# The last two tiles of a macaron layer on eight cores: kept down weights, and the last tile finished in three token blocks

### What is the reference?

```python
def swiglu_ffn(x, w_gu, w_down):
    gate, up = jnp.split(x @ w_gu, 2, axis=-1)
    return (jax.nn.silu(gate) * up) @ w_down          # 1024 -> 2 x 2816 -> 1024
def reference(x, ...):
    x = x + 0.5 * swiglu_ffn(rms_norm(x, ffn1_norm_g), ffn1_w_gu, ffn1_w_down)
    x = x + hybrid_mixer(rms_norm(x, mix_norm_g), ...)
    x = x + 0.5 * swiglu_ffn(rms_norm(x, ffn2_norm_g), ffn2_w_gu, ffn2_w_down)
    return rms_norm(x, final_norm_g)
```

### What was edited?

All eight down pieces of the second FFN stay on chip for the last two tiles: the first four in the ring's slots, which are not released, the other four (`keep`) in the unused third tile of `xT` and in the memory of the mixer's ring, which becomes one tensor. Tile 14 is done as before (`first`). Tile 15 is done in blocks of 256, 128 and 128 tokens (`block`). For each chunk of a block the squares are summed over the channels by a matmul with a matrix of ones (`add`), which the next slot issues ahead of its own matmuls. After the last chunk a block is normed and stored in two transfers (`done`); in the last block `add` and `done` follow in the same slot.

```diff
--- before.py
+++ after.py
@@ -264,7 +264,8 @@
         bif = sb("bif", [128, 8], F32)
         bv = sb("bv", [128, 512], BF16)
         fslot = [sb(f"fslot{i}", [128, SLOTW], BF16) for i in range(NF)]
-        mslot = [sb(f"mslot{i}", [128, 2048], BF16) for i in range(NM)]
+        mring = sb("mring", [128, NM * 2048], BF16)
+        mslot = [mring[:, i * 2048:(i + 1) * 2048] for i in range(NM)]
         ps = es.enter_context(nc.psum_tensor("ps", [128, 4096], F32))
         psb = ps[:, :].bitcast(BF16)
 
@@ -408,7 +409,8 @@
         F1SEQ = list(range(P_GU1, P_GU1 + 22)) + list(range(P_DN1, P_DN1 + 8))
         F2SEQ = list(range(P_GU2, P_GU2 + 22)) + list(range(P_DN2, P_DN2 + 8))
         MSEQ = [P_QK, P_O, P_QK + 1, P_O + 1, P_QK + 2, P_QK + 3, P_V, P_V + 1, P_U, P_G, P_U + 1] + list(range(P_G + 1, P_GU2))
-        fseq = F1SEQ * (NT - 1) + F2SEQ * 2 + F2SEQ * (NT // 2 - 1) + list(range(P_DN2, P_DN2 + KC))
+        fseq = F1SEQ * (NT - 1) + F2SEQ * 2 + F2SEQ * (NT // 2 - 1)
+        fseq = fseq[:-4]
         BGSEQ = [k for k in MSEQ if k not in converted] + F2SEQ
         ch_bg = [P.dma_chan(f"bg{q}") for q in range(2)]
         bg = {"n": 0}
@@ -582,6 +584,8 @@
             defer(s0 + KC + 1, norm.stats)
 
         ch_out = [P.dma_chan(f"out{q}") for q in range(8)]
+        ch_end = [P.dma_chan(f"end{q}") for q in range(6)]
+        ch_keep = [P.dma_chan(f"keep{q}") for q in range(4)]
         ch_sp = [P.dma_chan(f"spill{q}") for q in range(6)]
         ch_re = [P.dma_chan(f"back{q}") for q in range(4)]
 
@@ -637,17 +641,75 @@
                         defer(2, norms[h].stats)
                         finish(norms[h], t + h, h, 3, 4, 2)
 
-            def one_down(h, j):
-                down(P_DN2, h, j, norms[h], hd=hd[h])
+            slots = [lambda j=j: pair_up(j) for j in range(NFC)]
+            if not final:
+                return slots + [lambda j=j: pair_down(j) for j in range(KC)]
+
+
+
+            n0 = len(fseq) - 4
+            old = xT[:, 2, :, :].rearrange("p k t -> p (k t)").bitcast(BF16)
+            keep = [old[:, q * SLOTW:(q + 1) * SLOTW] for q in range(2)] + [mring[:, q * SLOTW:(q + 1) * SLOTW] for q in range(2)]
+
+            def load_kept():
+                for q, dst in enumerate(keep):
+                    k = P_DN2 + 4 + q
+                    dma("sp", ch_keep[q], dst, scr_d[k][:, 0:SLOTW], reads=[("scr", k, k + 1)], writes=[dst])
+            slots[NFC - 8] = lambda f=slots[NFC - 8]: [f(), load_kept()]
+
+            def first(j):
+                w = FR.at(n0 + j, P_DN2 + j) if j < 4 else keep[j - 4]
+                b = fbank()
+                for k in range(NFC):
+                    mm(PS(b), w[:, k * 128:(k + 1) * 128], HIDA(k), k == 0, k == NFC - 1)
+                x = xT[:, 0, j, :]
+                stt(x, PS(b), 0.5, x, ALU.mult, ALU.add)
+                defer(1, norms[0].square)
                 if j == KC - 1:
-                    defer(2, norms[h].stats)
-                    finish(norms[h], t + h, h, 3, 4 if h else 2, 1 if h else 2)
-
-            slots = [lambda j=j: pair_up(j) for j in range(NFC)]
-            if final:
-                slots += [lambda h=h, j=j: one_down(h, j) for h in range(2) for j in range(KC)]
-            else:
-                slots += [lambda j=j: pair_down(j) for j in range(KC)]
+                    defer(2, norms[0].stats)
+                    finish(norms[0], t, 0, 3, 2, 2)
+
+            state = {}
+
+            def block(lo, hi, j, ch):
+                w = FR.at(n0 + j, P_DN2 + j) if j < 4 else keep[j - 4]
+                nt = hi - lo
+                b = fbank()
+                for k in range(NFC):
+                    mm(PS(b, 0, nt), w[:, k * 128:(k + 1) * 128], G(k, lo, hi), k == 0, k == NFC - 1)
+                x = xT[:, 1, j, lo:hi]
+                stt(x, PS(b, 0, nt), 0.5, x, ALU.mult, ALU.add)
+                if j == 0:
+                    state[lo] = mbank()
+                s = state[lo]
+                q = sqt[:, turn("sq", 3), 0:nt]
+                act(q, x, AF.Square)
+
+                def add():
+                    mm(PS(s, 0, nt), onesb, q, j == 0, j == KC - 1)
+
+                def done():
+                    r = rs[:, 1, lo:hi]
+                    act(r, PS(s, 0, nt), AF.Ln, bias=EPS, scale=1.0 / D)
+                    act(r, r, AF.Exp, scale=-0.5)
+                    for m in range(2):
+                        for k in range(4 * m, 4 * m + 4):
+                            y = xT[:, 1, k, lo:hi]
+                            stt(y, y, pcol(GF + k), r, ALU.mult, ALU.mult)
+                        src = xT[:, 1, 4 * m:4 * m + 4, lo:hi]
+                        dst = out_d[t + 1].rearrange("p (k t) -> p k t", k=KC)[:, 4 * m:4 * m + 4, lo:hi]
+                        dma("sp", ch_end[2 * ch + m], dst, src, reads=[src])
+                if j < KC - 1:
+                    defer(1, add)
+                elif hi < T:
+                    defer(1, lambda: [add(), done()])
+                else:
+                    add()
+                    done()
+
+            slots += [lambda j=j: first(j) for j in range(KC)]
+            for ch, (lo, hi) in enumerate(((0, 256), (256, 384), (384, 512))):
+                slots += [lambda j=j, lo=lo, hi=hi, ch=ch: block(lo, hi, j, ch) for j in range(KC)]
             return slots
```

### What did one profiled run look like?

How to read it: one execution, slowest core, us unless ns; L and a number is a source line. 1 busy time by engine, 2 the same in 40 slices (tenths; PEclk the granted TensorE clock), 3 DMA queues, 4 the chain that set the end, 5 groups by cost and what they waited for, 6 DMA issues and landing times.

```text
span 5366.1 us, 78454 instructions; the slowest of 8 cores (5349.7 to 5366.1 us)
## 1 busy us (share of the span) xinstructions
PE 5231.2 (97%) x25347; PEld 2434.8 (45%) x25854; DVE 2239.0 (42%) x3581; ACT 1520.4 (28%) x2779; POOL 1324.3 (25%) x1525
## 2 busy tenths in 40 slices
PE   8999999999999999999999999999999999999998
PEld 3344444444444444444444444444444444444443
DVE  3145555454555554545555555453221212212122
ACT  2133333423333334233333332332111212111121
POOL 0132433333323333233233232331010010101001
PEclk9999999999999999999999999999999999999999
DMA  8976566665674554545545546555333424333343
GB/s 184 183 179 192 149 198 181 178 201 170 190 206 142 185 167 163 188 156 174 193 141 185 170 161 196 164 186 172 127 118 128 135 92 142 117 128 111 122 136 123
DMA packets 209725, 863.44 MB, mean 161 GB/s; under 512 B 23728, under 2 KB 23856, under 8 KB 203184
## 3 DMA queue, kind: packets, MB, share of 16 engines
q1 hardware_dynamic: 197712, 810.94, 46.3%
q0 software_dynamic: 11328, 47.19, 6.0%
q10 hardware_dynamic: 288, 0.28, 0.0%
HBM read 803.26 MB, written 132.12 MB: 174 GB/s over the span
## 4 chain that ended last, share of the span: by engine, by line
PE 92%; DMA 3%; POOL 2%; DVE 1%; issue 1%; ACT 1%; SPq 0%; POOLq 0%; DVEq 0%; ACTq 0%
PE ps L306 91%; DMA mslot<-scr 1%; DMA fslot<-wsrc 1%; POOL ub L330 1%; DMA xT<-x 1%; PE ps L310 0%; DVE xT L334 0%; POOL acc L330 0%; DVE hid L330 0%; DMA fslot<-scr 0%; POOL ktm L330 0%; ACT sqt L327 0%; ACT ktm L346 0%; POOL uh L348 0%; ACT mix L327 0%
## 5 line engine op out<-in xcount | busy, mean ns | idle before, releaser
L306 PE MATMUL ps<-xnF,fslot 128*128 128x512 bf16 x8208 | 1904.2, 381 | 27.8 <-DVE xnF L334 7.5
L306 PEld LDWEIGHTS ps<-xnF,fslot 128*128 128x128 bf16 x8448 | 823.9, 98 | 996.4 <-issue 37.1
L306 PE MATMUL ps<-hid,fslot 128*128 128x512 bf16 x4134 | 942.0, 381 | 15.5 <-DMA fslot<-wsrc 10.8
L330 POOL TENSOR_TENSOR acc<-acc,sqt 128x512 f32<-128x512 f32 x372 | 447.0, 1201 | 2013.6 <-ACT sqt L327 1986.5
L306 PE MATMUL ps<-xnM,mslot 128*128 128x512 bf16 x4024 | 929.2, 379 | 9.4 <-DMA mslot<-scr 3.4
L330 DVE TENSOR_TENSOR hid<-tmp,ps 128x512 bf16<-128x512 f32 x528 | 362.7, 687 | 1178.2 <-PE ps L306 1003.8
L327 ACT ACTIVATE tmp<-ps 128x512 f32<-128x512 f32 x704 | 417.6, 594 | 1451.2 <-PE ps L306 1237.8
L306 PEld LDWEIGHTS ps<-hid,fslot 128*128 128x128 bf16 x4224 | 414.0, 98 | 511.9 <-issue 21.4
L306 PE MATMUL ps<-xnM,fslot 128*128 128x512 bf16 x2762 | 633.8, 379 | 4.7 <-DVE xnM L334 0.9
L334 DVE SCALAR_TENSOR_TENSOR xT<-ps,xT 128x512 f32<-128x512 f32 x384 | 265.2, 691 | 871.7 <-PE ps L306 859.4
L306 PEld LDWEIGHTS ps<-xnM,mslot 128*128 128x128 bf16 x4096 | 396.6, 98 | 464.6 <-issue 6.6
(11 more groups left out here) (100 smaller groups left out, 3106.9 us busy)
## 6 DMA issues: line engine op xcount, KB each, us to landing
fslot<-scr SPq DMA_DIRECT2D x506, 512.0 KB, 3.6
mslot<-scr SPq DMA_DIRECT2D x416, 512.0 KB, 4.6
fslot<-scr SPq DMA_DIRECT2D x192, 704.0 KB, 4.8
xs<-xT SPq DMA_DIRECT2D x64, 512.0 KB, 4.0
xT<-xs SPq DMA_DIRECT2D x16, 2048.0 KB, 10.1
out<-xT SPq DMA_DIRECT2D x60, 512.0 KB, 5.5
xT<-x SPq DMA_DIRECT2D x14, 2048.0 KB, 15.5
scr<-wsrc POOLq DMA_DIRECT2D x46, 512.0 KB, 8.9
```

Of the source, the lines that this page charges most:

```text
L306: P.op("pe", lambda e: e.matmul(out, lhsT, rhs, start=start, stop=stop), reads=[lhsT, rhs], writes=[out])
L330: P.op(eng, lambda e: e.tensor_tensor(out, in0, in1, op), reads=[in0, in1], writes=[out])
```

### How long did it take before?

| what | before |
|---|---|
| time, median of 3 runs (lowest to highest) | 5502.42 us (5389.68 to 5818.41) |
| profiled execution: time, span of its slowest core | 5367.98 us, 5366.1 us |
| spans of the eight cores | 5349.7 to 5366.1 us |
| mean granted TensorE clock of the cores (1.0 is full) | 0.994 to 0.995 |
| PE busy, share of the span | 5231.2 us, 97% |
| DVE, ACT, POOL busy | 42%, 28%, 25% |
| HBM traffic over the span | 174 GB/s |

### What was expected?

PE was taken to bound the kernel until the last down matmul, then a 25.8 us tail. 38 us added minus 18 us saved, plus 15 us for clock, on 5366 gave about 5400; predicted 5402 us, range 5372 to 5470.

### Faster or slower?

Slower: a run takes 1.0% more time than it did.

The changed kernel takes 5465.61 us (median of 7 runs, 5429.69 to 6433.66), the kernel before 5389.98 us (median of 7, 5384.52 to 5818.41). The ratio is 1.0104 with a 95% interval of 1.0079 to 1.0129: slower by 1%, about 56 us of 5390 (43 to 70). The medians and extremes include executions in which a die ran at a lower granted clock; the ratio leaves those out. The profiled execution took 5431.43 us.

What follows compares the result with a forecast made beforehand.

Steps and rivals of the forecast that it cites:

- The tail behind the last down matmul: After tile 15's last down matmul, add, square, norm and stores were to take 8 us instead of 25.8, 18 us less.
- PE's waits: In tile 15's blocks, PE waits for add and square at 24 chunks: 30 us, plus 6 us between blocks.
- The lower clock: In tile 15's blocks, PE about half idle may lose clock: 38.7 us if in all three blocks, 15 us counted.
- The ones matmuls: In tile 15's blocks, the added matmuls that sum squares were to cost PE 1.5 us.
- +35 us forecast: Whole kernel: 38 us added minus 18 us of tail, 20 us slower, plus 15 us for the clock.
- within 2%: Whole kernel: the changed time stays within 2% of the time before, chance 0.92.
- 5366 + 35, about 5400 us, 0.6% slower: Whole kernel: the summed terms added to the profiled end at 5366.1 us, giving about 5400 us.
- The other side that the prediction named: At the ones matmuls, waits mostly hidden by queued work, only the shorter tail counts: faster, 5350 us; no separate chance.

### Why was the prediction right on the cause and wrong on the sum?

The main cause of the measured outcome is the place of the ones matmul in PE's order. Each chunk's sum of squares was issued directly behind the chunk and ahead of the next one, so PE stood idle while DVE added and ACT squared: 33.6 us in 24 waits, where the kernel before had none. With those matmuls issued one chunk later and nothing else changed, the stretch from tile 15's first down matmul to the end took 65.2 us instead of 104.4 us, against 64.2 us before the change. Over the eight cores the three were 63.3 to 65.6, 104.4 to 104.5 and 63.2 to 64.7 us.

Point by point, forecast and measured, for that stretch of the changed kernel:

- The tail behind the last down matmul was to shrink by 18 us. It shrank by 18.6 us, from 25.8 to 7.2 us, if it is counted from the end of PE's last matmul, the ones matmul of the last chunk, so that the wait ahead of that matmul stays with the waits below; from the end of the last down matmul it is 8.5 us, 17.3 us less. The gain is real.
- PE's waits were put at 36 us: 30 us for the 24 chunks of the three blocks and 6 us more between the blocks. They measured 34.3 us: 9.7 us at the two block boundaries (6.1 and 3.6), 0.7 us for the statistics of tile 14, the rest, 23.9 us, at the other chunks.
- The lower clock was to cost 15 us of a possible 38.7. It cost about 16.7 us: 15 of the 16 chunks of 128 tokens took 2.50 us for their matmuls instead of 1.39 us. All of it fell on the second and third block; the first stayed at a granted clock of 1.00 throughout. That 15 us came so near is luck: it was picked between nothing and all, and no row had sized it.
- The ones matmuls were to cost 1.5 us. PE's part of the stretch, up to the end of the last ones matmul, grew by 58.9 us (from 38.4 to 97.3); without the 34.3 us of waits and the 16.7 us of clock, 7.9 us are left for the 24 ones matmuls and, as far as is known, for PE running empty and refilling around each (no run separates the two). This is the term of the sum that was mis-sized, by about 6 us.

The terms therefore add up to +40 us measured against +35 us forecast. The direction and "within 2%" came out (ratio 1.0104, interval 1.0079 to 1.0129).

The step that failed is "5366 + 35, about 5400 us, 0.6% slower". It hung the sum on the span of one profiled execution, which was a short one: the kernel before has a median of 5389.98 us in 7 runs, and after its first three runs it stood at 5502.42 us. Beside that, 5402 us even reads as faster, and beside 5390 us as 12 us slower, where the ratio stands for 56 us; from 5390 us the same terms give 5425 to 5430 us, where the two shortest executions lie (5429.69 and 5431.43). The median of 5465.61 us was inside the range of 5372 to 5470 us only at its upper edge.

About 16 us of the 56 us that the ratio stands for (3 to 30 us by its interval) lie outside the stretch, and the prediction had no term for them. In the profiled executions the slowest core reached tile 15 at 5325.38 us instead of 5301.92 us, and 16.0 of these 23.5 us are longer waits of PE for the mixer's weights (31.2 us in 14 waits instead of 15.2 us in 9). Why these loads came later stays open. Two of the four executions behind the ratio took 5462.61 and 5465.61 us because two cores took 31 and 43 us longer than the longest of the other six, at a granted clock of 0.98 where the other six had 0.99; these two executions have no trace, so what happened there stays open. It is not the kept weights or the changed ring: with them alone the time was 0.9991 of before (0.9978 to 1.0004), and its slowest core waited 21.9 us for the mixer's weights, without a loss in time. Arrival at tile 15 scatters by itself: the slowest core reached it at 5301.92 us before, at 5325.38 us after, and at 5301.96 to 5317.94 us in the runs with other edits of the last tile, all behind the same work.

The other side that the prediction named, faster because the waits are hidden by queued work, did not occur in this order: PE waited at all 24 ones matmuls, and no matmul of a next chunk ran ahead of one that waited. The run that gave it one chunk to run removed 23 of the 34 us of waits. Even then the stretch was no shorter than before the change: the 18.6 us won in the tail went to 11.2 us of waits left (mostly between blocks), to four half-speed chunks (about 4.5 us) and to the ones matmuls.

The clock follows from the waits. The second block's first chunk ran at full speed, PE was then idle for 6.1 us, and every later chunk ran at the lower of the two levels (granted 0.50, which is 1.2 instead of 2.4 GHz). With that gap filled by spare matmuls down to 1.4 us the clock still fell on every core, on seven of them after 2 to 7 chunks of the second block and on one only in the third, and the stretch went from 104.4 us to between 91.0 and 100.8 us. So the long gap brings the clock down at once on every core, and the short waits alone bring it down too, but not at a fixed chunk; what decides when is not shown. The Trainium skill, page "TensorE: Matmul & The Clock Gate", section "HAM oscillation — how this bites in real kernels", describes matmul groups that are shorter than the waits between them and lose the clock at every group; there the waits are for DMA. The trace agrees at the block boundary, with a wait for ACT's square: 1.39 us of matmuls, 6.1 us of waiting, then 2.51 us for the next chunk; at the other chunks the waits are shorter than the matmuls. The same page's section "A second HAM failure mode: psum-queue depth-cycling" says that short idle times between groups can do it too; the run with the filled gaps agrees, where no wait of the second block was over 1.5 us and the clock fell on seven of eight cores in it.

### What carries over to other kernels?

A reduction on PE that consumes what other engines make of PE's own last result must be issued at least one group of matmuls later; the engine's order, not its load, decides whether the detour over two other engines (1.0 to 1.3 us here) is paid once or at every group. Cutting the last tile into blocks shortens the tail (25.8 to 8.5 us behind the last down matmul), but every cut brings a norm into the middle of the work: even with the ones matmuls issued later, the two waits behind these norms (5.3 and 4.1 us) and the slow chunks after them kept the stretch at 65.2 us, no shorter than before. Whether it pays once the next block's additions no longer queue behind the norm was not run. A sum of terms belongs on the middle of several runs, not on the one execution that was profiled.

### What did the runs show of the hardware that was not expected?

- Waits of about 1 us per 128-token chunk (1.39 us of matmuls per chunk) brought the clock down in the run with spare matmuls, on two cores after two chunks of the second block, on one not in that block at all, while waits of 1.3 us per 256-token chunk (2.56 us of matmuls) left it at 1.00 for the whole first block on all eight cores.
- With the ones matmuls issued later, after a gap of 5.34 us two chunks without gaps ran at half speed (2.50 and 2.55 us) and the third nearly at full speed (1.52 us); in the changed kernel, with a wait of about 1 us at most chunks, the half speed lasted for 57 us, to the last chunk.
- The waits for the mixer's weights differed threefold between cores that run the same program in one execution (10.3 to 31.2 us in the changed kernel) and the time at which they reached tile 15 by 37.9 us (5287.51 to 5325.38 us).
- A store held back the next block's first addition by 0.83 and 0.70 us (1.5 us in the list of waits). The kernel's own bookkeeping treats the rows of a store as one range, and so takes the tokens between them as read too. No run changed this alone.
